# The last expert's final step by column halves over all four weight blocks, and the closing RMSNorm tile by tile

**Profiler page.** How to read it: one execution, slowest core, us unless ns; L and a number is a source line. 1 busy time by engine, 2 the same in 40 slices (tenths; PEclk the granted TensorE clock), 3 DMA queues, 4 the chain that set the end, 5 groups by cost and what they waited for, 6 DMA issues and landing times.

```text
span 1407.3 us, 18196 instructions
## 1 busy us (share of the span) xinstructions
PE 1393.3 (99%) x6872; PEld 1165.4 (83%) x6872; DVE 1203.0 (85%) x1450; ACT 1023.4 (73%) x1291; POOL 60.9 (4%) x68
## 2 busy tenths in 40 slices
PE   9999999999999999999999999999999999999997
PEld 8787888888888888888888888888888888888885
DVE  6885766667877999999999999999999999999996
ACT  5764655445764888888878888888887888888885
POOL 0010000000011200100000000000000001000000
PEclk9999999999999999999999999999999999999999
DMA  8714851253616999999999999999999999999960
GB/s 286 276 69 188 329 204 42 91 187 121 238 61 246 411 407 412 395 406 381 368 403 360 380 386 397 373 369 405 373 370 402 369 370 387 397 375 375 413 262 32
DMA packets 187226, 433.42 MB, mean 308 GB/s; under 512 B 7904, under 2 KB 14784, under 8 KB 187136
## 3 DMA queue, kind: packets, MB, share of 16 engines
q1 hardware_dynamic: 183952, 421.93, 79.3%
q0 software_dynamic: 2752, 8.71, 2.1%
q10 hardware_dynamic: 432, 1.57, 0.3%
HBM read 425.75 MB, written 6.46 MB: 307 GB/s over the span
## 4 chain that ended last, share of the span: by engine, by line
PE 98%; ACT 1%; DVE 1%; issue 0%; POOL 0%; POOLq 0%; ACTq 0%; DVEq 0%
PE ps L1857 81%; PE ps L2147 6%; PE ps L2150 3%; PE ps L1983 1%; PE ps L2217 1%; PE ps L1948 1%; PE ps L1964 1%; PE ps L2058 1%; PE ps L2286 1%; PE ps L1848 0%; PE ps L2028 0%; PE ps L2190 0%; PE ps L2178 0%; PE ps L2041 0%; PE ps L2031 0%
## 5 line engine op out<-in xcount | busy, mean ns | idle before, releaser
L1857 PE MATMUL ps<-split,hTs 128*128 128x512 f32 (+2 forms) x3456 | 798.5, 389 | 0.7 <-ACT z L980 0.4
L1857 PEld LDWEIGHTS ps<-split,hTs 128*128 128x128 f32 x3456 | 635.7, 188 | 127.4 <-issue 3.3
L1569 DVE TENSOR_TENSOR split<-ring_a,split 128x1024 fp32r<-128x1024 f32 (+2 forms) x480 | 574.8, 1211 | 85.8 <-ACT split L1084 28.2
L1095 ACT ACTIVATE split<-ring_a 128x1024 fp32r<-128x1024 f32 x384 | 406.8, 1061 | 96.3 <-PE ps L1857 96.2
L1569 DVE TENSOR_TENSOR split<-ring_b,split 128x1024 fp32r<-128x1024 f32 x322 | 389.4, 1222 | 61.9 <-ACT split L1084 30.9
L1857 PE MATMUL ps<-split,acts 128*128 128x512 f32 x1584 | 370.4, 390 | 0.0
L1095 ACT ACTIVATE split<-ring_b 128x1024 fp32r<-128x1024 f32 x288 | 304.7, 1061 | 75.3 <-PE ps L1857 75.3
L1857 PEld LDWEIGHTS ps<-split,acts 128*128 128x128 f32 x1584 | 296.4, 188 | 61.2 <-DVE split L1569 0.2
L2147 PE MATMUL ps<-hTs,split 128*128 128x512 f32 x352 | 88.5, 393 | 1.3 <-DVE hTs L1569 1.3
L2147 PEld LDWEIGHTS ps<-hTs,split 128*128 128x128 f32 x352 | 63.5, 189 | 13.4 <-DVE hTs L1569 2.0
L961 ACT ACTIVATE split<-ring_a 128x1024 fp32r<-128x1024 f32 (+2 forms) x64 | 60.3, 978 | 12.4 <-PE ps L1857 7.6
(11 more groups left out here) (223 smaller groups left out, 679.5 us busy)
## 6 DMA issues: line engine op xcount, KB each, us to landing
ring_a<-in_w_exp_gate SPq DMA_DIRECT2D x32, 2048.0 KB, 10.6
ring_a<-in_w_exp_up SPq DMA_DIRECT2D x32, 2048.0 KB, 10.5
ring_a<-in_w_exp_down SPq DMA_DIRECT2D x32, 2048.0 KB, 11.0
ring_b<-in_w_exp_gate SPq DMA_DIRECT2D x24, 2048.0 KB, 10.2
ring_b<-in_w_exp_up SPq DMA_DIRECT2D x24, 2048.0 KB, 11.1
ring_b<-in_w_exp_down SPq DMA_DIRECT2D x24, 2048.0 KB, 10.7
ring_a<-in_w_in SPq DMA_DIRECT2D x8, 2048.0 KB, 8.5
ring_a<-in_w_out SPq DMA_DIRECT2D x4, 2048.0 KB, 10.8
```

The source lines that it names most:

```text
L1095: act.activation(ex_unit(v)[0], ex_part(c, u), ACT.Copy).then_inc(hi_done, 1)
L1569: dve.tensor_tensor(dst, src, high.bitcast(F32), ALU.subtract).then_inc(signal, 1)
L1857: ins = pe.matmul(dst, a[ia], b[ib], start=(first and i == 0), stop=(last and i == 2))
```

**Starting point.**

| | before |
|---|---|
| median of 3 runs | 1409.0 us (1408.88 to 1411.49) |
| the profiled execution | 1409.19 us |
| its span | 1407.3 us |
| busy: TensorE, VectorE, ScalarE, GpSimd | 1393.3, 1203.0, 1023.4, 60.9 us |
| the chain that ended last, by engine | PE 98%, ACT 1%, DVE 1% |
| granted TensorE clock, mean | 0.999 |

**Computes.**

```
def _rmsnorm(x, g):
    y = xf * lax.rsqrt(jnp.mean(xf * xf, axis=-1, keepdims=True) + NORM_EPS)
    return y * g
...
for e in range(N_EXPERTS):
    y = y + gates[:, e:e + 1] * _swiglu(t, w_gate[e], w_up[e], w_down[e])
x = x + y
...
return _rmsnorm(x, g_final)        # (1, 256, 1024) float32
```

**Patch.** It touches three places.

1. TensorE, the last down step of expert 7: before, blocks 0 and 1 were done first for both column halves, then blocks 2 and 3 by column halves. Now all four blocks are done by column halves: 12 matmuls for half 0, then 12 for half 1. As for two blocks before, the waits for the splits of all blocks in the list stand ahead of the first matmul.
2. The closing RMSNorm: sums, roots and rows are made for each tile by itself. VectorE makes columns 0 to 511 of both tiles and ScalarE columns 512 to 1023; before, VectorE made all of tile 0 and ScalarE all of tile 1. GpSimd makes two roots of one column instead of one of two.
3. The stores: tile 0 whole, then tile 1's first half on SyncE's queue, and its second half on ScalarE's queue. Before, all three were on SyncE's, tile 0 between the halves of tile 1.

```
@@ TensorE: down(i, j, quarters)
-                ends = (2, 3) if n == (LAST_ITEM + 1) * EX_STEPS - 1 else ()
+                ends = (0, 1, 2, 3) if n == (LAST_ITEM + 1) * EX_STEPS - 1 else ()
                 ...
                     both = [unit(i, EX_POS[("d", j)], q) for q in ends]
                     for h in range(2):
                         for q, parts in zip(ends, both):
                             ins = three(ps[:, 2 + h, :], ...)
                         if h == 0:
                             ins.then_inc(last_half, 1)
-                    ins.then_inc(unit_done, 2)
+                    ins.then_inc(unit_done, len(ends))
@@ SyncE: store()
-                rows = out[0].rearrange("(t p) d -> p t d", p=P)
-                for h in range(2):
-                    sp.wait_ge(out_act, h + 1)
-                    if h == 1:
-                        sp.wait_ge(out_ready, 1)
-                        sp.dma_start(rows[:, 0, :], hn[:, 0, :]).then_inc(stored, 16)
-                    sp.dma_start(rows[:, 1, xcols(h)], hn[:, 1, xcols(h)]).then_inc(stored, 16)
+                sp.wait_ge(out_ready, 1)
+                sp.wait_ge(out_act, 1)
+                sp.dma_start(out_rows[:, 0, :], hn[:, 0, :]).then_inc(stored, 16)
+                sp.wait_ge(out_ready, 2)
+                sp.dma_start(out_rows[:, 1, xcols(0)], hn[:, 1, xcols(0)]).then_inc(stored, 16)
@@ GpSimd
-            pool.wait_ge(x_last, 2)
-            pool.tensor_tensor(x_g[:, 0, :], x[:, 1, xcols(0)], g_row[:, xcols(0)], ALU.mult).then_inc(xg_0, 1)
-            pool.wait_ge(fin_sum, 1)
-            pool.tensor_tensor(fin_rstd[:, :], fin_v[:, :], half_neg[:, 0:TILES], ALU.pow).then_inc(fin_r, 1)
+            pool.wait_ge(x_last, 3)
+            pool.tensor_tensor(x_g[:, 0, :], x[:, 0, xcols(1)], g_row[:, xcols(1)], ALU.mult).then_inc(xg_0, 1)
+            for t in range(TILES):
+                pool.wait_ge(fin_sum, t + 1)
+                pool.tensor_tensor(fin_rstd[:, t:t + 1], fin_v[:, t:t + 1], half_neg[:, 0:1], ALU.pow).then_inc(fin_r, 1)
@@ ScalarE: last_norm()
-                act.wait_ge(fin_r, 1)
-                for h in range(2):
-                    act.wait_ge(xg_1 if h else xg_0, 1)
-                    act.activation(hn[:, 1, xcols(h)], x_g[:, h, :], ACT.Copy, scale=fin_rstd[:, 1:2]).then_inc(out_act, 1)
+                for t in range(TILES):
+                    act.wait_ge(fin_r, t + 1)
+                    act.wait_ge(xg_1 if t else xg_0, 1)
+                    act.activation(hn[:, t, xcols(1)], x_g[:, t, :], ACT.Copy, scale=fin_rstd[:, t:t + 1]).then_inc(out_act, 1)
+                act.wait_ge(out_act, 2)
+                act.dma_start(out_rows[:, 1, xcols(1)], hn[:, 1, xcols(1)]).then_inc(stored, 16)
@@ VectorE: last_norm()
-                dve.tensor_tensor(x_g[:, 1, :], x[:, 1, xcols(1)], g_row[:, xcols(1)], ALU.mult).then_inc(xg_1, 1)
                 dve.wait_ge(fin_sq, TILES)
                 link(dve.tensor_scalar(fin_e[:, :], fin_ss[:, 0, :], EPS, None, ALU.add))
-                dve.wait_ge(fin_sq, 2 * TILES)
-                dve.tensor_tensor(fin_v[:, :], fin_ss[:, 1, :], fin_e[:, :], ALU.add).then_inc(fin_sum, 1)
-                dve.wait_ge(fin_r, 1)
-                dve.scalar_tensor_tensor(hn[:, 0, :], x[:, 0, :], fin_rstd[:, 0:1], g_row[:, :], ALU.mult,
-                                         ALU.mult).then_inc(out_ready, 1)
+                for t in range(TILES):
+                    dve.wait_ge(fin_sq, TILES + t + 1)
+                    dve.tensor_tensor(fin_v[:, t:t + 1], fin_ss[:, 1, t:t + 1], fin_e[:, t:t + 1], ALU.add).then_inc(fin_sum, 1)
+                    if t == 0:
+                        dve.tensor_tensor(x_g[:, 1, :], x[:, 1, xcols(1)], g_row[:, xcols(1)], ALU.mult).then_inc(xg_1, 1)
+                for t in range(TILES):
+                    dve.wait_ge(fin_r, t + 1)
+                    dve.scalar_tensor_tensor(hn[:, t, xcols(0)], x[:, t, xcols(0)], fin_rstd[:, t:t + 1], g_row[:, xcols(0)],
+                                             ALU.mult, ALU.mult).then_inc(out_ready, 1)
```

More of the change, by code:

```diff
@@ L486, in build @@
         r_row, r_wide = hn[:, 0, 0:SEQ], hn[:, 1, 0:SEQ].rearrange("p (t n) -> p t n", t=TILES)
+        out_rows = out[0].rearrange("(t p) d -> p t d", p=P)
         spare = xgT_cols[(LAST_ITEM + 1) % 2].rearrange("p i c n -> p i (c n)")
@@ L511, in build @@
         small_in = sem("small_in")
-        g_done = sem("g_done")
         slot_in = [sem(f"slot_in{i}") for i in range(RING)]
@@ L601, in build @@
         xg_0, xg_1, out_act = sem("xg_0"), sem("xg_1"), sem("out_act")
-        stored = sem("stored")
+        stored, stored_again = sem("stored"), sem("stored_again")
         block = ctx.enter_context(nc.Block())
@@ L789, in _ @@
                     expert_items(r * EXPERTS)
-                sp.wait_ge(out_ready, 1 + TILES)
+                sp.wait_ge(out_ready, 2 * TILES)
+                sp.wait_ge(stored, 16)
+                sp.dma_start(out_rows[:, 1, xcols(1)], hn[:, 1, xcols(1)]).then_inc(stored_again, 16)
+                sp.wait_ge(stored_again, 16)
             store()
@@ L886, in more_rounds @@
                 pool.wait_ge(xy_again, 16 * TILES)
-                pool.wait_ge(out_ready, 1)
-                pool.wait_ge(out_act, 2)
+                pool.wait_ge(out_ready, TILES)
+                pool.wait_ge(out_act, TILES)
                 gather(EXPERTS)
@@ L1196, in put_out @@
                     if i == EXPERTS:
-                        act.wait_ge(out_ready, 1)
+                        act.wait_ge(out_ready, TILES)
+                        act.wait_ge(stored, 16)
                     elif scatters_before(i):
@@ L1789, in gain_rest @@
                                             None, ALU.mult)
-                ins.then_inc(g_done, 1)
+                link(ins)
             def lambda_sums():
```

**Forecast.** It took one chain behind the last expert as the bound: TensorE busy until the last down products, nothing overlapping after. +2.35 us for later one-hot products, -0.8 us at the end: about +1.5 us, 1410.5 us, range 1408.8 to 1412.6.

**After the run.** The kernel needs nearly the same time, 0.16% more.

| | before | after |
|---|---|---|
| median of 20 runs | 1408.88 us | 1411.94 us |
| lowest, highest | 1408.46, 1411.49 us | 1410.25, 1412.72 us |
| the profiled execution, its span | 1409.19, 1407.3 us | 1412.11, 1410.3 us |
| granted TensorE clock over the span | 0.999 | 0.997 |

The ratio of the comparison is 1.0016, with a 95% interval of 1.0010 to 1.0023: a small rise, clear of the noise. The medians lie 3.06 us apart; the ratio gives 2.3 us, since four of the 20 executions of the kernel before took 1411.1 to 1411.5 us and count in it. Of the 20 executions after, six took 1410.25 to 1410.83 us and fourteen 1411.68 to 1412.72 us.

What follows compares the result with a forecast made beforehand.

Steps and rivals of the forecast that it cites:

- TensorE idles between the previous step and the last split, about 2.7 us.: Last down step: the middle 12 products have nothing to start on, TensorE idles, and all 24 run behind 1392.25.
- The first column half: Last down step: ends about 1.3 us later, with 12 products behind the split instead of 6.
- The one-hot products come 2.35 us later.: Behind the last down products: their 0.35 us wait for VectorE goes; they begin near 1397.95 instead of 1395.60, +2.35 us.
- The clock probably holds through the gap.: New TensorE idle of 2.7 us: clock expected to hold, having held longer than that behind the last product before.
- strongest rival: TensorE's new idle drops the clock; 24 products cost up to 5 us more, near 1415 us; slower overall given 0.15.
- The narrower rows and the second queue bring 0.8 us.: Closing norm and stores: last rows 0.65 instead of 1.28 us, last issue on ScalarE's queue at 1402.05 without the delay, -0.8 us.
- The last root: Closing norm: about 0.25 us later, since a gain product now stands on VectorE before the last sum.

**Why the prediction was right on the whole, and wrong on the clock.**

The main cause of the rise is that the last down step now waits for all four weight splits before its first matmul. TensorE, which had been busy without a break there, stands for 2.50 us, and then in most executions does the first part of the remaining work at half clock. With this part of the change alone the kernel took 1412.71 us, against 1408.95; with the same order of matmuls and each wait at its own block it took 1408.31 us.

The prediction was 1410.5 us, within a range of 1408.8 to 1412.6; 1411.94 was measured. Its steps:

1. *TensorE idles between the previous step and the last split, about 2.7 us.* Right: the timeline says "2.50 <-DVE split". The products for two of the blocks had been what TensorE did while VectorE made the last split. That split could not come earlier, because ScalarE's part of it waits for a buffer that TensorE frees with the last products ahead of the gap: its last piece starts at 1388.96, behind a wait of 0.32 us that TensorE ended, and VectorE ends 2.3 us after that start. The first column half was forecast 1.3 us later, where six more products of 0.236 us are 1.4; nothing hangs on it, since the one-hot products stand behind the second half.
2. *The one-hot products come 2.35 us later.* Right for a full clock. Filling the gap with useless matmuls, which keeps the wait and saves the clock, gave 1410.52 us; the changed norm and stores with the old down step gave 1408.27. The difference, 2.25 us, is the price of the wait by itself. The traces say the same: from the start of the last products of the previous step to the first one-hot product it is 8.84 us before (1386.76 to 1395.60) and 11.04 us with the gap filled (1385.68 to 1396.72), 2.20 us more. In the kernel after it is 12.65 us.
3. *The clock probably holds through the gap.* Wrong, and this is the step that missed. The argument was that behind the very last product of the kernel before, which ended at 1398.48, the clock was still 0.89 on average over 1400 to 1404, so it had outlasted several idle microseconds. It had: the windows show it full until 1403 and then falling. But one such stretch is no bound for another. In the kernel after it fell at about 1391.7, some 2.7 us after the last product before the gap and 0.3 us after work had begun again, and the 24 products took 7.31 instead of 5.69 us. Over the runs the clock is worth 1411.94 - 1410.52 = 1.4 us. The prediction had this as its strongest rival, at up to 5 us and 1415 us. The mechanism of the rival was the right one, its size was not: the clock came back after about 3.4 us at half speed, which costs half of that.
4. *The narrower rows and the second queue bring 0.8 us.* Mis-sized: the trace shows nothing of it at the end. The forecast let the last row begin as soon as the last root is there and take 0.65 us. But VectorE and ScalarE each still make two rows of 512 columns, one behind the other, and the first of them waits for the first root. Counted from the last add to x, these rows begin 2.54 us behind it (before: 2.60) and end 3.96 us behind it (before: 3.93). The first root does start 0.3 us earlier than the wide one did (1.55 against 1.84 us behind that add), but takes 0.96 us instead of 0.72; its sum waits behind all four adds on VectorE. The last root, forecast about 0.25 us later, ends 0.5 us later (3.04 against 2.56 us behind that add), and that costs nothing, since it is ready before the first rows are done. The second queue does bring the last issue forward, from 4.36 to 3.98 us behind that add. But the first store is issued 3.35 us behind it in both kernels, from there the transfers fill the 16 DMA engines for some 2 us (a share of 0.98 to 1.04 in the windows), and the span ends 8.8 us behind the add in both: the last piece, issued earlier, takes 4.2 us to land. Leaving the last down step as it was and keeping the rest of the change did come out 0.7 us lower, near the forecast 0.8, but that is luck as far as the traces show, and its 95% interval (a ratio of 0.9985 to 1.0003) includes no change at all: 0.3 us near 56 us go with the early semaphore, and the rest is open.

So the forecast of 1410.5 us came out 1.4 us below the median, by about the cost of the clock, which its sum had at nothing. The three differences of medians, 2.25 us for the wait, 1.4 for the clock and -0.7 for everything else, add up to the whole of 3.0 us by how they are made, each starting where the other ends, so their sum is no further proof; the traces of one execution each give 2.20 us for the wait and 1.6 for the clock (12.65 less 11.04), and that is independent of them.

That the two groups of executions differ by this fall is borne out by the mean granted clock of each: 0.998 in all six that took 1410.25 to 1410.83 us, 0.997 in all fourteen that took 1411.68 us or more, and 3.4 us at half clock are 0.001 of the span. The six also have the time of the kernel with the filled gap. A trace was taken of one execution, of the longer group. Why the clock fell in some executions and not in others stays open. The kernel before has falls of its own: nine of its 52 executions beside the experiments took 1411.2 to 1411.5 us at a mean clock of 0.995 or 0.996, all others 1409.4 us or less at 0.998 or 0.999; where in the kernel the clock fell in them, no trace shows.

On the clock, the Trainium skill, page "TensorE: Matmul & The Clock Gate", section "Part 1: The HAM clock gate", says that the gate passes either half or all of the pulses according to how busy the array has lately been. The trace agrees: 1.00 and 0.50 in the windows, with values between (0.84 and 0.95, and 0.58 and 0.67 near the end) only where a change falls inside one. The same section says that when a change comes varies from run to run, which fits the two groups of executions.

On the second queue, the Trainium skill, page "DMA: Bandwidth & Descriptors", section "Issuing engines are not separate DMA queues", says that transfers of different engines run on the same 16 DMA engines, and that two issuing engines save only the time to issue. The trace agrees: the last issue came 0.4 us earlier, the share of the DMA engines rose and fell at the same distance from the last add to x as before, and the end did not move.

**What to carry to other kernels.**

Waits collected in front of a group of matmuls make the whole group as late as its last operand, so when a group is made larger, look at what the engine did while that operand was being made, and put each wait at its own use. A gap on TensorE is to be priced twice, once for its length and once for the work behind it at half clock; here a gap of 2.5 us was enough in fourteen of twenty executions. Cutting rows in half does not end them earlier when the same engine makes both halves behind the same root: count from when the first can begin, and how many each engine makes. An earlier issue of the last store is worth nothing where the stores before it already keep the DMA engines full.

**What the runs showed of the hardware that was not expected.**

- The granted clock fell after the gap was over: full for the 2.5 us in which TensorE stood, half from 0.3 us into the next work. A gap is therefore not cleared by a full clock within it. The kernel with the last down step alone shows the same, some 0.2 us into the next work.
- Nine useless matmuls in the gap (2.17 us of work, 0.49 us still idle) made the kernel 1.4 us faster: the clock stayed at 1.00.
- In the profile's spans, which are rough for GpSimd, one power took 0.72 us for two columns, and the two of one column took 0.96 and 0.54 us, 1.49 us together: halving so few columns did not halve the cost.
- VectorE's add of the norm's constant to two columns took 0.49 us in all five traces with the new closing part, against 0.16 us without it. In each of the five it ended 0.02 us after GpSimd's gain product, which now runs beside it. That the one holds the other up fits, but was not tried.
